# Gathering the expert rows v as four slots of 32 tokens and summing them on four column tiles

## The chip, the cores and the metric

The kernel runs on one core of one Trainium2 chip. The metric is device time in microseconds (us) of one execution. TensorE (PE) multiplies matrices and writes its results to PSUM. VectorE (DVE) and ScalarE (ACT) do elementwise work, GpSimd (POOL) issues the indirect gathers, and SyncE (SP) issues the plain loads. The engines run side by side and are held in step by semaphores.

## What is computed

The reference is a two-layer block over 512 tokens (256 context, 256 latent), 1024 channels, all in float32. Each layer is a mixer followed by a PEER feed-forward, and the PEER part is what the change touches. In short:

```python
def peer_ffn(h, w_q, keys, u, v):          # per block of 128 tokens
    q = (xb @ w_q).reshape(128, 8, 2, 128)
    s = einsum('thpd,phkd->thpk', q, keys)
    vals, idx = top_k(s, 16)               # for each half of the key
    cand = vals[:, :, 0, :, None] + vals[:, :, 1, None, :]   # 16 x 16 sums
    top_s, pos = top_k(cand, 16)           # 16 experts for each head
    e = take_along_axis(cidx, pos)         # their numbers, 0 to 16383
    g = softmax(top_s)
    act = gelu(einsum('thkd,td->thk', u[e], xb))
    return einsum('thk,thkd->td', g * act, v[e])
```

Each token has 8 heads with 16 experts each, so 128 rows of u and 128 rows of v (4 KB each) are fetched for it. Layer 0 does this for 512 tokens, layer 1 for the 256 latent ones: 6 blocks of 128 tokens, 768 gathers of u and 768 of v.

## The kernel before

Work goes in phases with a barrier between them: the even mixer, `peer(0, ...)` with 4 tiles of 128 tokens, the odd mixer, `peer(1, ...)` with 2 tiles, the last norm. In a PEER phase one tile has 8 heads `j` and 128 slots `s` (16 per head). All tiles but the last are one body in a hardware loop.

- POOL (L755, L764) alternates a gather of u and one of v. A gather fetches one row for each of 128 tokens, 512 KB. u runs `LAG` = 20 slots ahead of v. A gather of u waits until the dot product has freed its buffer (8 buffers, `dots_done`), a gather of v until PE has used its buffer (4 buffers, `v_added`). POOL issues in order, so a wait for one kind holds both.
- DVE (L962) takes the dot product of each u row with the token's activations, one slot at a time. Between the dots stand the 16 steps of `choice`, the top-k search for the head two further on. At a head's end come the first steps of gelu, and `weigh` (L937) makes the 16 weights, behind the second dot of the next head.
- ACT computes the tanh of gelu (L813) and turns each weight column into a diagonal 128x128 matrix (L831, `diag`). It copies queries and scores out of PSUM, and at a tile's end the sums (L845).
- PE (L1068) multiplies `diag` by the v rows: two products 128x128 by 128x512 for each slot, summed in PSUM over all 128 slots. Within a head it also makes the queries (L1022) and scores (L1033) of the head four further on. After head 6 it turns the next tile's activations into token order (`by_token`, L1040), on which DVE's first dot of that tile waits.

A float32 product appears as two MATMUL records in the trace, a transpose as one.

Of the kernel before, what the change touches and what calls it, by code (L numbers as in the profile page):

```python
# [22 lines left out]
P = 128  # L23
# [14 lines left out]
PH = 8  # L38
NK = 128
TOPK = 16  # L40
SLOTS = PH * TOPK
PIECE_J = 4
PIECES = 2 * N_MOD * KT // PIECE_J
MOD_RING = 2
U_RING, V_RING = 8, 4
LAG = 20
# [7 lines left out]
def offsets(spec):  # L54
# [12 lines left out]
    ("ident", P), ("ml_gate_b", 1), ("ml_head_g", ML_H), ("q_norm_g", Q_LORA // P), ("kv_norm_g", KV_LORA // P)])  # L67
CONSTS, N_CONSTS = offsets([
    ("chan_dft", 2, P), ("time_dft", 2, 2, SEG), ("rope_cos", SEG),
    ("rope_sin", SEG), ("rope_swap", QD), ("causal", 2, 2, SEG), ("pick", 2 * ML_H, P),  # L70
    ("iota", TOPK)])
# [101 lines left out]
def backbone(nc, hT0, cols_in, consts_in, mod_w, ev_in, ev_out, even_in, od, w_uq,  # L173
             w_uk, w_uv, od_out, peer_q, peer_keys, peer_u, peer_v, out):
    with ExitStack() as ctx:
# [21 lines left out]
        consts = sb("consts", [P, N_CONSTS])  # L197
# [10 lines left out]

        def const(name):
            return field(consts, CONSTS, name)  # L210
# [46 lines left out]
        even_w = esb("even_w", [P, N_EVEN])  # L257
        silu_t = esb("silu_tanh", [P, KT, 2])
# [68 lines left out]
        with nc.Block() as block:  # L327
            @block.sync
            def _(sp_eng):
# [13 lines left out]
                for c in range(7):  # L343
# [3 lines left out]
                    if c == 3:  # L347
                        sp_eng.dma_start(consts[:], consts_in).then_inc(consts_loaded, 16)
# [210 lines left out]
            def _(pe):  # L559
# [31 lines left out]
                for n, (kind, i, *rest) in enumerate(UNITS0):  # L591
# [24 lines left out]
                    else:  # L616
# [3 lines left out]
                        for tl in range(2):  # L620
                            for m in range(2):
                                last = pe.matmul(bank[:, 0:SEG], xw[:, 2 * s + tl, j, m * P:(m + 1) * P],
                                                 const("time_dft")[:, m, tl], start=(tl + m == 0),
                                                 stop=(tl + m == 2))
                    last.then_inc(unit0_out, 1)
                    if (kind, i) == ("proj", RG_H + 2):
# [3 lines left out]
                        for j in range(2):  # L630
                            for m in range(2):
                                last = pe.matmul(ps[:, 0, (2 * j + m) * 64:(2 * j + m) * 64 + 64],
                                                 const("chan_dft")[:, m], field(even_w, EVEN, "fn_w")[:, j],
# [31 lines left out]
        def peer(layer, first_token, tiles, late=None, ahead=None):  # L665
# [17 lines left out]
            v_rows, _ = view(weights, peer_free, V_RING, D)  # L683
            diag = psb("diag", [P, TOPK, P])
# [13 lines left out]
            expert = psb("expert", [P, PH, TOPK], I32)  # L698
            soft = psb("soft", [P, 2, TOPK + 4])
# [21 lines left out]
            diag_ready = psem("diag_ready")  # L721
            v_added = psem("v_added")
# [7 lines left out]
            q_ps, s_ps = ps[:, 4, 0:2 * P], ps[:, 5, 0:2 * NK]  # L730
            dve_steps = psem("dve_steps")
            norm = late and peer_norm(layer, late, 6)
            next_norm = ahead and ahead(4)

            def tokens_of(t):
                return bass.ds(t * P + first_token, P)
# [3 lines left out]
            with nc.Block() as block:  # L740
# [6 lines left out]
                def _(pool):  # L747
# [13 lines left out]
                    def gather_v(t, s):  # L761
                        pool.wait_ge(v_added, t * SLOTS + (s + 1 + SLOTS - V_RING))
# [1167 lines left out]
```

## Time and profile before

| | us |
|---|---|
| median of 3 runs | 2862.96 (2861.06 to 2864.89) |
| the profiled execution's own time | 2870.3 |
| its span, first to last instruction | 2868.5 |
| PE busy | 2306.9 (80%) |
| DVE busy | 1650.0 (58%) |
| POOL busy | 1453.2 (51%) |
| bytes moved by gathers | 805.40 MB of 913.22 MB |

The PEER phase of layer 0 runs from about 330 to 1785 us of the span, that of layer 1 from about 2115 to 2855. A busy share is an average; which engine paces a stretch is read from the waits. In the timeline a row gives the start, the busy time, the engine, the line, the operation and its tiles, how many instructions were merged, and in brackets the idle time before it with what ended it.

### The profile page before, as it was taken

What the parts mean: (1) busy time and instruction counts of PE and PEld (TensorE: products, weight loads), DVE (VectorE), ACT (ScalarE), POOL (GpSimd) and SP (SyncE); (2) the same over time, 40 slices, a digit from 0 to 9 for tenths busy, and PEclk for the clock granted to TensorE, in tenths of its full rate; (3) what the DMA queues carried; (4) which work ended last, traced back from release to release, by engine and by line L of the source; (5) the groups of instructions that cost most, each with busy time, mean ns of one, the idle gap of its engine ahead of it and who ended that gap; (6) DMA issues with size and microseconds to landing.
All of it is one profiled execution on the core that took longest, in us unless ns stands there. A gap on an engine that the chain in (4) does not pass through costs nothing. (4 is left out here: it accounts for less than half of the span.)

```text
span 2868.5 us, 26803 instructions
## 1 busy us (share of the span) xinstructions
PE 2306.9 (80%) x7296; PEld 1114.6 (39%) x7296; DVE 1650.0 (58%) x4025; ACT 565.5 (20%) x1497; POOL 1453.2 (51%) x1548
## 2 busy tenths in 40 slices
PE   7998848788788887887878887999865887888787
PEld 3445623333333333333333333555562333333333
DVE  3223486666666666666666652255658666666651
ACT  2561211111111111111111112134421111111112
POOL 0000066766666666667666773000016667667773
PEclk9998979999999999999999999999888999999998
DMA  8347399999999999999999997310049999999996
GB/s 361 147 179 304 120 340 382 395 379 382 359 379 392 389 375 364 381 397 383 376 397 383 400 396 274 143 59 1 27 187 354 376 388 391 384 392 377 401 408 213
DMA packets 231774, 913.22 MB, mean 318 GB/s; under 512 B 25537, under 2 KB 27713, under 8 KB 224833
## 3 DMA queue, kind: packets, MB, share of 16 engines
q0 software_dynamic: 221184, 805.40, 72.5%
q1 hardware_dynamic: 10432, 105.99, 9.2%
q8 instruction: 65, 1.06, 0.2%
q14 instruction: 93, 0.75, 0.1%
HBM read 910.25 MB, written 1.05 MB: 318 GB/s over the span
## 5 line engine op out<-in xcount | busy, mean ns | idle before, releaser
L1068 PE MATMUL banks<-weights,peer_diag 128*128 128x512 f32 x3072 | 1490.4, 617 | 464.1 <-DMA weights<-in_peer_v_dram,peer_expert 319.1
L962 DVE CUSTOM_DVE_ANT_0 peer_u_rows<-peer_u_rows,banks 128x1024 f32<-128x1024 f32 x768 | 937.4, 1221 | 644.2 <-DMA peer_u_rows<-in_peer_u_dram,peer_expert 590.3
L755 POOL DMA_INDIRECT peer_u_rows<-in_peer_u_dram,peer_expert x768 | 727.1, 947 | 814.6 <-issue 502.0
L1068 PEld LDWEIGHTS banks<-weights,peer_diag 128*128 128x128 f32 x3072 | 537.8, 191 | 1355.9 <-issue 892.8
L764 POOL DMA_INDIRECT weights<-in_peer_v_dram,peer_expert x768 | 721.3, 939 | 415.6 <-issue 191.9
L831 ACT ACTIVATE peer_diag<-cols,peer_weight 128x128 f32<-128x128 f32 x768 | 237.5, 388 | 11.6 <-PE banks L1068 11.0
L1022 PEld LDWEIGHTS banks<-peer_xs,weights 128*128 128x128 f32 x1536 | 182.9, 196 | 28.4 <-issue 19.1
L1022 PE MATMUL banks<-peer_xs,weights 128*128 128x128 f32 x1536 | 183.9, 279 | 9.0 <-ACT peer_xs L788 9.0
L793 ACT ACTIVATE peer_q<-banks 128x256 f32<-128x256 f32 x48 | 18.4, 384 | 680.3 <-PE banks L1022 680.3
L813 ACT ACTIVATE peer_gelu_t<-peer_gelu_t 128x16 f32<-128x16 f32 x48 | 10.4, 216 | 630.6 <-DVE peer_gelu_t L985 630.6
L601 PE MATMUL banks<-uT,weights 128*128 128x512 f32 x224 | 99.4, 602 | 4.7 <-ACT uT L156 4.7
L1598 PE MATMUL banks<-uT,weights 128*128 128x256 f32 (+3 forms) x304 | 95.9, 478 | 3.9 <-ACT uT L156 3.9
L1236 POOL COPY weights<-odd_work 32x512 f32<-32x512 f32 x8 | 4.5, 606 | 159.9 <-DVE odd_work L1460 159.9
L1598 PEld LDWEIGHTS banks<-uT,weights 128*128 128x128 f32 (+2 forms) x304 | 57.6, 190 | 41.9 <-issue 36.2
L576 PE MATMUL banks<-weights,silu 128*32 128x512 f32 x384 | 54.2, 690 | 18.3 <-DMA weights<-in_mod_w_dram 18.2
L601 PEld LDWEIGHTS banks<-uT,weights 128*128 128x128 f32 x224 | 43.3, 194 | 59.1 <-issue 58.1
L962 DVE DVE_READ_ACCUMULATOR2_ANT peer_dot<- 128x1 f32 x768 | 63.3, 82 | 0.0
L798 ACT ACTIVATE peer_scores<-banks 128x256 f32<-128x256 f32 x48 | 18.4, 384 | 225.6 <-PE banks L1033 225.6
L129 PE MATMUL banks<-squares,ones 128*128 128x256 f32 (+2 forms) x154 | 47.9, 450 | 17.3 <-ACT squares L123 16.2
L649 PE MATMUL banks<-uT,even_mixer 128*128 128x256 f32 x256 | 58.0, 390 | 3.6 <-issue 3.6
L649 PEld LDWEIGHTS banks<-uT,even_mixer 128*128 128x128 f32 x256 | 50.2, 197 | 10.9 <-issue 3.7
L948 DVE SCALAR_TENSOR_TENSOR hT<-banks,modc,hT 128x128 f32<-128x128 f32 x48 | 13.3, 343 | 69.5 <-PE banks L1049 69.5
(242 smaller groups left out, 1638.8 us busy)
## 6 DMA issues: line engine op xcount, KB each, us to landing
weights<-in_mod_w_dram SPq DMA_DIRECT2D x24, 2048.0 KB, 9.1
weights<-in_peer_q_dram SPq DMA_DIRECT2D x8, 2048.0 KB, 13.3
peer_u_rows<-in_peer_u_dram,peer_expert POOLq DMA_INDIRECT x768, 6.4
weights<-in_peer_v_dram,peer_expert POOLq DMA_INDIRECT x768, 6.4
weights<-in_od_dram SPq DMA_DIRECT2D x4, 2048.0 KB, 14.6
weights<-in_ev_in_dram SPq DMA_DIRECT2D x7, 1024.0 KB, 24.8
even_mixer<-in_ev_out_dram SPq DMA_DIRECT2D x1, 4096.0 KB, 14.0
weights<-in_od_out_dram SPq DMA_DIRECT2D x1, 4096.0 KB, 13.5
```

The lines of the kernel that those rows point to most:

```text
L129: pe.matmul(self.bank, ones, self.squares[:, d % 2, 0:self.tokens], start=(d == 0), stop=(d == self.blocks - 1)).then_inc(self.summed, 1)
L576: last = pe.matmul(rows_ps[i % 2][32 * q:32 * q + 32], silu[:, k], mod_ring[:, i % MOD_RING, k], start=(k < 4), stop=(k >= 4))
L601: last = pe.matmul(bank, w_in[:, i // 2, k, i % 2 * P:i % 2 * P + P], uT[:, k], start=(k == 0), stop=(k == KT - 1))
L649: last = pe.matmul(ps[:, BANK[unit % 4], 0:SEG], w_out[:, k, n * P:(n + 1) * P], mixT[:, k, segs[side]], start=(k == 0), stop=(k == KT - 1))
L755: pool.indirect_dma_start(out=u_rows[:, s % U_RING, :], out_offset=None, in_=peer_u[layer], in_offset=bass.IndirectOffsetOnAxis(ap=expert[ ...
L764: pool.indirect_dma_start(out=v_rows[:, s % V_RING, :], out_offset=None, in_=peer_v[layer], in_offset=bass.IndirectOffsetOnAxis(ap=expert[ ...
L793: act.activation(q_sb[:].rearrange("p a b -> p (a b)"), q_ps, ACT.Copy).then_inc(q_taken, 1)
L831: act.activation(diag[:, k], ident, ACT.Copy, scale=weight[:, j, k:k + 1]).then_inc(diag_ready, 1)
L962: dve.tensor_tensor_reduce(out=u_rows[:, r], in0=u_rows[:, r], in1=f_tok, scale=1.0, scalar=0.0, op0=ALU.mult, op1=ALU.add, accum_out=dot[ ...
L1022: last = pe.matmul(q_ps[:, half * P:half * P + P], w_q[hp // 4][:, k, hp % 4 * P:hp % 4 * P + P], xs[:, k], start=(k == 0), stop=(k == KT ...
L1068: last = pe.matmul(acc[:, half], diag[:, k], v_rows[:, r, half * 512:half * 512 + 512], start=(s == 0), stop=(s == SLOTS - 1))
L1598: last = pe.matmul(bank[0:rows, 0:size], w[:, k, i * P:i * P + rows], uT[:, k, tokens], start=(k == 0), stop=(k == KT - 1))
```

## The change

- A gather of v now fetches rows for 32 tokens and 4 slots (partition 32q+i holds slot 4g+c, token 32c+i at quarter q). Four gathers make a group that PE sums at once. The expert numbers and the weights have to be moved from token order into this order.
- PE does that with `move`: 16 products of `ident[:, 32c:32c+32]` with 4 columns of the source, for the weights of each head (`move_weights`) and for its expert numbers (`move_experts`). DVE copies the numbers out (`keep_experts`), and multiplies the moved weights by a 32x32 identity into `diag` (`spread_weights`). ACT no longer makes `diag`.
- For each group PE runs 8 products of a 128x32 `diag` with 128x512 v rows, one for each of 4 column tiles and 2 halves, in place of 8 products 128x128.
- The buffers for v go from 4 to 8, `LAG` from 20 to 24. PE waits for four landings ahead of a group, POOL for a group's end ahead of a v gather.
- The loops over tiles are written out. The constant table is split: the DFT part is loaded in the first phase, the rest in the odd mixer. `iota` moves into `cols`.

```diff
-U_RING, V_RING = 8, 4
-LAG = 20
+U_RING, V_RING = 8, 8
+QUADS = 4
+QROWS = P // QUADS
+LAG = 24
 ...
                     def gather_v(t, s):
-                        pool.wait_ge(v_added, t * SLOTS + (s + 1 + SLOTS - V_RING))
+                        at = s % 4 * 4 + s % TOPK // 4
+                        if s % TOPK == 0:
+                            pool.wait_ge(experts_moved, t * PH + s // TOPK + 1)
+                            pool.sem_inc(turn, 1)
+                        pool.wait_ge(v_added, (t + 1) * GROUPS + (s - V_RING) // 4 + 1)
                         pool.sem_inc(turn, 1)
                         pool.indirect_dma_start(
-                            out=v_rows[:, s % V_RING, :], out_offset=None, in_=peer_v[layer],
+                            out=v_rows[s % V_RING], out_offset=None, in_=peer_v[layer],
                             in_offset=bass.IndirectOffsetOnAxis(
-                                ap=expert[:, s // TOPK, s % TOPK:s % TOPK + 1], axis=0)
+                                ap=expert_q[:, s // TOPK, at:at + 1], axis=0)
                         ).then_inc(v_landed[s % V_RING], 16)
 ...
-                                act.activation(diag[:, k], ident, ACT.Copy,
-                                               scale=weight[:, j, k:k + 1]).then_inc(diag_ready, 1)
 ...
+                    def keep_experts(n, h):
+                        dve.wait_ge(experts_out, n + 1)
+                        dve.tensor_copy(expert_q[:, h], moved_ps).then_inc(experts_moved, 1)
+
+                    def spread_weights(t, j):
+                        dve.wait_ge(weights_out, t * PH + j + 1)
+                        if t * PH + j >= 2:
+                            dve.wait_ge(v_added, GROUPS + (t * PH + j - 1) * TOPK // 4)
+                        full = [P, TOPK, QROWS]
+                        dve.tensor_tensor(diag[:, j % 2], moved_ps.unsqueeze(2).to_broadcast(full),
+                                          col("eye").unsqueeze(1).to_broadcast(full),
+                                          ALU.mult).then_inc(diag_ready, 1)
 ...
                                 if k == 1 and j > 0:
                                     weigh(t, j - 1)
+                                if k == 4 and t * PH + j > 0:
+                                    spread_weights(*divmod(t * PH + j - 1, PH))
+                                if k == 7 and t * PH + j > 0 and (j < 7 or more):
+                                    keep_experts(t * PH + j + 1, (j + 1) % PH)
 ...
+                            move_weights(t, j)
+                            if j < 6 or more:
+                                move_experts(t * PH + (j + 2), t * PH + j + 1)
 ...
+                                for s in range(first, first + 4):
+                                    pe.wait_ge(v_landed[s % V_RING],
+                                               t * (16 * SLOTS // V_RING) + 16 * (s // V_RING + 1))
+                                if g == 0:
+                                    pe.wait_ge(diag_ready, t * PH + (j + 1))
                                 for half in range(2):
-                                    last = pe.matmul(acc[:, half], diag[:, k], v_rows[:, r, half * 512:half * 512 + 512],
-                                                     start=(s == 0), stop=(s == SLOTS - 1))
+                                    for c in range(QUADS):
+                                        last = pe.matmul(
+                                            acc[QROWS * c:QROWS * (c + 1), half], diag[:, j % 2, 4 * c + g],
+                                            v_rows[(first + c) % V_RING][:, half * 512:half * 512 + 512],
+                                            start=(first == 0), stop=(first == SLOTS - 4))
 ...
+                    def move(src):
+                        for q in range(QUADS):
+                            for c in range(QUADS):
+                                last = pe.matmul(moved_ps[QROWS * q:QROWS * (q + 1), 4 * c:4 * c + 4],
+                                                 ident[:, QROWS * c:QROWS * (c + 1)], src[:, q::QUADS],
+                                                 start=True, stop=True)
+                        return last
```

How the order of instructions changes is shown at two places. The first is PE within a head of a PEER tile. Before, these rows run from one slot's products to the next (L1068 is the product with `diag`, L1022 a query):

```order
L1066 REGISTER_ALU
L1068 MATMUL banks<-weights,peer_diag 128x512 x2
L1066 REGISTER_ALU
L1068 MATMUL banks<-weights,peer_diag 128x512 x2
L1022 MATMUL banks<-peer_xs,weights 128x128 x16
L1066 REGISTER_ALU
L1068 MATMUL banks<-weights,peer_diag 128x512 x2
```

In the changed kernel a head's end and the next head's start read so (L1098 is the product with `diag`, L1117 is `move`):

```order
L1098 MATMUL banks<-weights,peer_diag 32x512 x8
L1098 MATMUL banks<-peer_v_rows,peer_diag 32x512 x8
L1117 MATMUL banks<-peer_weight,cols 32x4 x16
L1117 MATMUL banks<-peer_expert_f,cols 32x4 x16
L1098 MATMUL banks<-weights,peer_diag 32x512 x8
L1046 MATMUL banks<-peer_xs,weights 128x128 x16
L1098 MATMUL banks<-peer_v_rows,peer_diag 32x512 x8
```

Both moves stand between the last group of a head and the first of the next. The second place is DVE around the fifth dot of a head, before (L962 is the dot, L892 and L893 a step of `choice`):

```order
L962 ISA peer_u_rows,peer_dot<-peer_u_rows,banks 128x1024
L962 ISA peer_dot 128x1
L892 MAX_INDEX peer_ids<-peer_vals,peer_scores 128x8
L893 MAX_INDEX peer_ids<-peer_vals,peer_scores 128x8
L962 ISA peer_u_rows,peer_dot<-peer_u_rows,banks 128x1024
```

and in the changed kernel (L981 is the dot, L949 `spread_weights`):

```order
L981 ISA peer_u_rows,peer_dot<-peer_u_rows,banks 128x1024
L981 ISA peer_dot 128x1
L949 TENSOR_TENSOR peer_diag<-banks,cols 128x512
L895 MAX_INDEX peer_ids<-peer_vals,peer_scores 128x8
L896 MAX_INDEX peer_ids<-peer_vals,peer_scores 128x8
L981 ISA peer_u_rows,peer_dot<-peer_u_rows,banks 128x1024
```

The product that builds `diag`, which waits for PE's move, now stands between the fifth and the sixth dot.

## Rows read from the trace of the kernel before

**Rows 1.** Costliest groups, the v products: busy, mean ns, idle before, releasers.
```profile
L1068 PE MATMUL banks<-weights,peer_diag 128*128 128x512 f32 x3072 | 1490.4, 617 | 464.1 <-DMA weights<-in_peer_v_dram,peer_expert 319.1
```

**Rows 2.** Timeline of POOL, tile 2: start, busy, what, idle before it.
```profile
1018.83 0.94 POOL L755 DMA_INDIRECT peer_u_rows<-in_peer_u_dram,peer_expert  x1 [0.30 <-issue]
1022.80 0.94 POOL L764 DMA_INDIRECT weights<-in_peer_v_dram,peer_expert  x1 [3.03 <-PE banks L1068]
```

**Rows 3.** Timeline of PE, the queries of two heads in succession.
```profile
1015.51 3.73 PE L1022 MATMUL banks<-peer_xs,weights 128*128 128x128 f32 x32
...
1059.67 3.73 PE L1022 MATMUL banks<-peer_xs,weights 128*128 128x128 f32 x32
```

**Rows 4.** Stretches: busy of PE, PEld, DVE, ACT, POOL, then clock, DMA share, GB/s.
```profile
1640.00:1700.00 60.00, 47.67 (x103) 16.88 (x102) 35.80 (x77) 6.40 (x22) 44.66 (x49) 1.00 1.03 419
```

**Rows 5.** Line L764, gathers of v: time from issue to landing.
```profile
DMA to landing us min/median/max: 4.1/6.4/7.9
```

**Rows 6.** Timeline of PE, first phase: 128x32 products on four column tiles, and small ones.
```profile
226.19 1.92 PE L576 MATMUL banks<-weights,silu 128*32 128x512 f32 x16
228.05 1.05 PE L565 MATMUL banks<-cols,mod_rows 128*128 128x2 f32 x8
233.30 3.64 PE L576 MATMUL banks<-weights,silu 128*32 128x512 f32 x16 [4.20 <-DMA weights<-in_mod_w_dram]
236.87 1.87 PE L565 MATMUL banks<-cols,mod_rows 128*128 128x2 f32 x8
```

**Rows 7.** Stretches around these products, columns as in rows 4.
```profile
226.00:230.00 4.00, 3.05 (x26) 1.52 (x25) 3.90 (x7) 0.60 (x1) 0.00 (x0) 1.00 0.97 365
233.00:240.00 7.00, 6.70 (x32) 2.86 (x36) 0.72 (x2) 0.60 (x1) 0.00 (x0) 0.50 1.00 424
```

**Rows 8.** Weight loads of PE by form, 9 to 320 us.
```profile
L565 PEld LDWEIGHTS banks<-cols,mod_rows 128*128 128x128 f32 x176 | 23.7, 210 | 25.9 <-issue 18.4 <-ACT mod_rows L365 7.5
...
L576 PEld LDWEIGHTS banks<-weights,silu 128*32 128x32 f32 x368 | 11.1, 119 | 43.8 <-issue 40.4 <-DMA weights<-in_mod_w_dram 2.9 <-ACT mod_rows L365 0.3
```

**Rows 9.** Timeline of PE, odd mixer: small transposes.
```profile
1928.29 0.43 PE L1631 MATMUL banks<-cols,weights 36*128 36x36 f32 x4
```

**Rows 10.** Timeline at the first dots: a gather of u that waits for a dot.
```profile
358.71 1.22 DVE L962 CUSTOM_DVE_ANT_0 peer_u_rows<-peer_u_rows,banks 128x1024 f32<-128x1024 f32 x1 [0.38 <-PE banks L1040]
359.86 0.08 DVE L962 DVE_READ_ACCUMULATOR2_ANT peer_dot<- 128x1 f32 x1
360.75 0.94 POOL L755 DMA_INDIRECT peer_u_rows<-in_peer_u_dram,peer_expert  x1 [1.29 <-DVE peer_dot L962]
...
383.03 1.23 POOL L764 DMA_INDIRECT weights<-in_peer_v_dram,peer_expert  x1 [0.30 <-issue]
```

**Rows 11.** Timeline of DVE, the step of `choice` behind the fifth dot.
```profile
1008.62 0.09 DVE L892 MATCH_VALUE_LOAD peer_ids<-peer_vals,peer_scores 128x8 f32 x1
...
1009.09 0.28 DVE L893 FIND_INDEX8 peer_ids<-peer_vals,peer_scores 128x8 uint32<-128x128 f32 x1
```

**Rows 12.** Costliest groups of DVE: a product of 128x512.
```profile
L922 DVE TENSOR_TENSOR peer_hot<-peer_pair_f,consts 128x512 f32<-128x512 f32 x48 | 33.3, 694 | 1.7
```

**Rows 13.** Waits of the whole trace: total us, times, longest.
```profile
DVE peer_u_rows L962 <- PE banks L1040: 45.3, 5, 11.5
DVE peer_weight L937 <- ACT peer_gelu_t L813: 35.9, 10, 9.1
```

**Rows 14.** Timeline of ACT, the copy that follows each tile's last sum.
```profile
741.45 1.08 ACT L845 ACTIVATE uT<-banks 128x512 f32 x2 [22.70 <-PE banks L1068]
1449.44 1.09 ACT L845 ACTIVATE uT<-banks 128x512 f32 x2 [22.23 <-PE banks L1068]
1777.48 1.09 ACT L845 ACTIVATE uT<-banks 128x512 f32<-128x512 f32 x2 [28.37 <-PE banks L1068]
2521.57 1.08 ACT L845 ACTIVATE uT<-banks 128x512 f32<-128x512 f32 x2 [22.52 <-PE banks L1068]
2849.72 1.08 ACT L845 ACTIVATE uT<-banks 128x512 f32<-128x512 f32 x2 [30.55 <-PE banks L1068]
```

More of the change, by code:

```diff
@@ L41 @@
 SLOTS = PH * TOPK
+GROUPS = SLOTS // 4
 PIECE_J = 4
@@ L682, in peer @@
             u_rows = psb("u_rows", [P, U_RING, D])
-            v_rows, _ = view(weights, peer_free, V_RING, D)
-            diag = psb("diag", [P, TOPK, P])
+            v_low, _ = view(weights, peer_free, 4, D)
+            v_high = psb("v_rows", [P, V_RING - 4, D])
+            v_rows = [v_low[:, r] for r in range(4)] + [v_high[:, r] for r in range(V_RING - 4)]
+            diag = psb("diag", [P, 2, TOPK, QROWS])
             xs = psb("xs", [P, KT, P])
@@ L730, in peer, with turn_ps @@
             q_ps, s_ps = ps[:, 4, 0:2 * P], ps[:, 5, 0:2 * NK]
+            moved_ps = ps[:, 6, 0:TOPK]
             dve_steps = psem("dve_steps")
[L732 removed]
+            norm = late and peer_norm(layer, late, 7)
             next_norm = ahead and ahead(4)
             def tokens_of(t):
[L736 removed]
+                return slice(t * P + first_token, (t + 1) * P + first_token)
+            def turn_ps(n):
+                return ps[:, 6 if n == 2 * tiles - 1 else 7, :]
             with nc.Block() as block:
@@ L779, in _ @@
                         gather_u(0, s)
-                    with pool.Fori(0, tiles - 1) as t:
-                        tile(t, True)
-                    tile(tiles - 1, False)
+                    for t in range(tiles):
+                        tile(t, t < tiles - 1)
                 @block.scalar
@@ L860, in _ @@
                                         lambda d, _: modc[:, layer, 3, d, 1:2])
-                    with act.Fori(0, tiles - 1) as t:
-                        tile(t, True)
-                    tile(tiles - 1, False)
+                    for t in range(tiles):
+                        tile(t, t < tiles - 1)
                 @block.vector
@@ L998, in _ @@
                         norm.dve_scale(dve, norm_steps)
-                    with dve.Fori(0, tiles - 1) as t:
+                    for n in range(2):
+                        keep_experts(n, n)
+                    for t in range(tiles):
                         dve.sem_clear(own)
-                        tile(Steps(dve, own), t, True)
-                    dve.sem_clear(own)
-                    tile(Steps(dve, own), tiles - 1, False)
+                        tile(Steps(dve, own), t, t < tiles - 1)
+                    spread_weights(tiles - 1, PH - 1)
                     if next_norm:
@@ L1087, in _ @@
                     by_token(0)
+                    for n in range(2):
+                        move_experts(n, 0)
                     for arrived in w_q_loaded:
                         pe.wait_ge(arrived, 16)
-                    with pe.Fori(0, tiles - 1) as t:
-                        tile(t, True)
-                    tile(tiles - 1, False)
+                    for t in range(tiles):
+                        tile(t, t < tiles - 1)
                     pe.wait_ge(sum_taken, tiles + 1)
@@ L1838, in lay_out @@
     put("ident", np.eye(P))
+    put("eye", np.tile(np.eye(QROWS), (QUADS, 1)))
+    put("iota", np.broadcast_to(np.arange(TOPK), (P, TOPK)))
     put("cond", np.stack([blocks_of(c_ctx), blocks_of(c[0])], 2))
```

124 lines of the change are left out of this document (69 added, 55 removed).

## The prediction

> **What bounds the kernel now.** I read the costliest groups first, then POOL's and PE's timeline in a PEER tile, then the waits at the tile borders. PE's v products are busy 1490.4 us and the engine still idles 464.1 us before them, mostly for landings [rows 1]: PE is full but is not the pacer. POOL's timeline shows the pacer: a gather is 0.94 us busy with 0.30 us before the next, whatever precedes it [rows 2], so 1.24 us each. In a stretch without queries the kernel runs at just that: 49 gathers in 60 us, 419 GB/s [rows 4]. A head has 32 gathers, so it cannot take less than 32 x 1.24 = 39.7 us. It takes 44.2 us between two queries [rows 3]. The reader is to see one gap of 3.03 us before a v gather, released by PE [rows 2]: the query (3.73 us [rows 3]) makes PE late, the four v buffers run out, and POOL, in order, holds the u gathers too. What could be won is thus 44.2 - 39.7 = 4.5 us a head, 48 heads, some 200 us at most, and none of PE's busy time as such.
>
> **PE's work for a group.** The four-way products have a counterpart in the first phase: 16 records 128x32 by 128x512 take 1.92 us where the granted clock is 1.00, and 3.64 us where it is 0.50 (2.4 and 1.2 GHz) [rows 6, 7]. That is exactly a group's 16 records. Four slots cost 4 x 1.94 = 7.8 us before (1490.4 / 768). So the query no longer hurts: a group is due every 9.94 us, and even 3.64 + 3.73 us fits in that.
>
> **Which clock.** After a group PE idles 9.94 - 3.64 = 6.3 us for the next landings (less where a query or score stands between). The row at 233.30 shows a group that starts after 4.20 us of idle time and runs at the low clock [rows 6, 7]. I take 3.64 us for groups 1 to 3 of a head. The Trainium skill (TensorE: Matmul & The Clock Gate, HAM oscillation) says the same of short bursts of products between waits for transfers: each burst starts at the lower clock; by the opposite, 1.92 us, a head would be 1.7 us shorter. The trace agrees with the page.
>
> **The new chain at a head's border.** This is the part that sets the time. `move_weights(j)` stands behind the last group of head j-1 on PE. `spread_weights(j)` stands behind the fifth dot of head j+1 on DVE, and u runs only 24 slots ahead. By POOL's order DVE is there when v slot 16j-1 has just been issued, and PE needs that slot's landing and product first. So DVE waits, its sixth dot (slot 16j+21) is late, and POOL's gather of u slot 16j+29, which reuses its buffer, waits. The gathers behind it, through v slot 16j+15, wait with it, and this slot is the last of the group ahead of the next move. The loop, in us:
> - 21 gathers from u 16j+29 to v 16j+15: 21 x 1.24 = 26.0
> - landing, 6.4 [rows 5], and 0.1 for PE to start
> - last group at the low clock, 3.64 [rows 6]
> - `move_weights`, M
> - wake of DVE 0.05, a product of 128x512 0.70 [rows 12], 0.05
> - `choice` behind the fifth dot, 1009.37 - 1008.62 = 0.75 [rows 11]
> - the sixth dot 1.24, and 0.81 until POOL starts (359.94 to 360.75) [rows 10]
>
> Sum: 39.75 + M, against POOL's own 39.7. `move_experts` and `keep_experts` lie inside it: DVE reaches the copy 5.4 us after the spread, PE's second move ends M later. DVE's own work fits too: it is 58% busy before, and the new steps add 1.1 us a head. POOL's extra wait per head and ACT's missing `diag` cost and give nothing: ACT is not waited for in this loop.
>
> **M.** A move is 16 products, 32 records, with 4 moving columns and 32 weight columns, four products in succession on one column tile. The trace has no such row. From above: 8 records with 128 weight columns take 1.05 us at the high clock and 1.87 at the low [rows 6], 0.11 and 0.22 each, so 32 take 3.7 or 7.2. From below: the loads of 32 columns are shorter, 119 against 210 ns mean [rows 8], and four might overlap as in the group: about 1.2. The nearest row in size is four small transposes in 0.43 us [rows 9], near 0.06 each at the high clock with a tail of 0.2: 2.2 us for 32. The weights here are narrower, the clock partly low. I take 2.5. By the Trainium skill (TensorEngine Tiling, Instruction Overhead) a product costs about 60 cycles however few its columns: M would be an estimated 0.8 to 1.6 us, and the whole 34 to 67 us less. The rows of 2-column products, 0.11 us each with 128 weight columns, are above that, so the sum stays with the rows.
>
> So a head takes 42.25 us where this loop holds.
>
> **Tile borders.** Two waits exist already: DVE's first dot of a tile waits for `by_token`, behind head 6 on PE (45.3 us in 5, up to 11.5), and `weigh` waits for a tanh that stands behind the tile's last sum on ACT (longest 9.1) [rows 13]. Both happen when DVE is ahead of v, and `LAG` 24 puts it four slots, 9.9 us, further ahead, while u still has 8 buffers. At the first: u slot 8 of the next tile is due 1.24 us after v slot 111, but the last group of head 6 ends 10.1 us after that slot. Transposes 1.5, dot 1.24, POOL 0.81 and small change: it comes 4.0 us after the group, and the u gather that the loop above puts at M + 3.6 = 6.1 comes at 4.0 + 10 x 1.24 = 16.4. That adds 10.3 us. At the second: copy and tanh 1.6, `weigh` 0.2, `choice` 0.75, dot 1.24, POOL 0.9 put u slot 26 at 4.7 us and slot 29 at 12.1 instead of 6.1: 6.0 more. A border costs 16.3 us over the loop; there are four.
>
> **The sum,** from tile ends [rows 14], against before:
> - First tile, layer 0. Two moves ahead of the first dot push it 3.7 us; four more u gathers paced by dots 5.7 us. First v at 392.4 for 383.03 [rows 10], v slot 15 at 432.4, head 0 ends at 442.5. Seven heads and the first border: 442.5 + 7 x 42.25 + 10.3 = 748.6, before 741.5: +7.1.
> - Two inner tiles: 8 x 42.25 + 16.3 = 354.3 each; before (1449.4 - 741.5) / 2 = 354.0: +0.6 for both.
> - Last tile: 6 x 42.25 + 6.0 = 259.5 to the end of head 5. Then u runs out and v alone is paced by landing and group, 6.4 + 3.64 + 0.9 us for every five slots from a group's last gather on, with one move and spread between: 61 us. 320.5, before 328.0: -7.5.
> - Layer 1: first tile +8.0 (same steps), last tile -7.6.
>
> Together +0.6 us on the profiled 2870.3. The median of the runs shown is 7.3 lower, 2862.96, so 2864 us.
>
> Edits at nothing: the written-out loops (a gather's gap is the same 0.30 in looped and unlooped tiles), and the split table, 1.3 MB less early and as much more in the odd mixer, where the page shows few DMA bytes. Were the second load exposed it would cost 3 us.
>
> **Rivals.**
> - *POOL's floor.* If PE's clock holds, or M is near 1.2 us and landings nearer 6, the loop falls under 39.7 and POOL paces: 42 head borders x (42.25 - 39.7) = 107 us less, 2757. For it: POOL does reach that pace [rows 4]. Against: idle PE gets the low clock [rows 7]. Half-way cases give 2760 to 2820.
> - *The move is as dear as a 128-column product (slower).* PE, head border. M = 5.9 between the clocks gives 42 x 3.4 = 143 more: 3007; at 7.2, 3061. It decides from M just above 2.5, where the sum passes the time before. For it: eight such records do cost 1.87 us at the low clock [rows 6]. Against: their weights are four times as wide.
> - *V buffers bind after all.* Landing 6.4, group 3.64 and 0.9 make 10.9 us of the 12.4 that five slots give; a landing of 7.9 [rows 5] makes it 12.4. With the maximum of four landings deciding, 1 to 3 us a head are possible: 2906 to 2990.
> - *The four tiles run in turn.* A group would take 16 x 0.43 = 6.9 us, 3.2 more in the loop: 2998. Rows 6 speak against it.
>
> **How the numbers follow.** The loop as worked out, within 1 us a head (42 us): 56 in 100, from 2822 to 2906. POOL's floor or half-way: 18. Dear move: 10. V buffers and longer landings: 12. Tiles in turn: 4. About 0.2%, 6 us, is what a measurement of this kernel can tell from no change. The likeliest case lies around the old time, 25 below, 7 within, 24 above. Faster: 25 + 18 = 43. Same: 7, put at 8. Slower: 24 + 26 = 50, put at 49. The range 2785 to 2945 leaves out half of the floor case and most of the dear ones. The best single number is 2864, but the sign is open, since 42 borders multiply each tenth of a microsecond in M or in a landing.
>
> **What would show it.** PE busy on L1098 far below 1490 us, granted clock near 0.5 to 0.7 in PEER tiles instead of 1.00. DVE's `diag` product (L949) waiting for PE's move several us in nearly every head; one POOL gap of 2.5 us a head before a u gather released by a dot, none before v gathers around the query. 42 us from one query to the next. L981 waiting about 20 us for the transposes at each tile border, and POOL 10 there. The forecast fails if a move's 32 records take other than 1.5 to 3.5 us, if a group in mid-tile takes 1.92 us, or if v gathers wait for PE.

## The result and the profile after

The changed kernel takes 2820.2 us (median of 4 runs, 2816.3 to 2821.0), the kernel before on the same chip 2863.9 us. The ratio is 0.984, 95% interval 0.981 to 0.986: 44 us less. The forecast was 2864 us, within a range that holds the measured time. The profiled execution has a span of 2818.3 us.

From the page: busy time and TensorE's granted clock in 40 slices, then the costliest groups (busy, mean ns of one | idle before, releasers).

```profile
PE 1597.2 (57%) x10368; PEld 828.7 (29%) x10368; DVE 1687.9 (60%) x4169; ACT 335.1 (12%) x729; POOL 1461.9 (52%) x1548
...
PEclk9998955676666666655666566999885666666566
...
L1098 PE MATMUL banks<-weights,peer_diag 128*32 128x512 f32 x1536 | 338.7, 1030 | 490.8 <-DMA weights<-in_peer_v_dram,peer_expert_q 490.8
L1098 PE MATMUL banks<-peer_v_rows,peer_diag 128*32 128x512 f32 x1536 | 300.3, 921 | 453.6 <-DMA peer_v_rows<-in_peer_v_dram,peer_expert_q 453.6
...
L949 DVE TENSOR_TENSOR peer_diag<-banks,cols 128x512 f32<-128x512 f32 x48 | 33.1, 690 | 419.0 <-PE banks L1117 419.0
...
L1117 PE MATMUL banks<-peer_weight,cols 128*32 128x4 f32 x1536 | 54.2, 188 | 72.1 <-DVE peer_weight L956 72.1
...
L1117 PEld LDWEIGHTS banks<-peer_weight,cols 128*32 128x32 f32 x1536 | 56.6, 138 | 127.5 <-issue 114.9
```

The two L1098 rows answer to [rows 1]: 1490.4 us of v products have become 639.0 us. The kernel gained 44 us while PE lost 851 us of work: PE did not pace it, and the experiments below show that the 44 us do not come from the smaller products either. The granted clock is now 5 to 7 tenths in the PEER phases, where it was 1.00 in [rows 4]. The L949 row is the new wait: DVE stands 419.0 us in all for the moved weights.

The waits of the whole trace (total us, times, longest):

```profile
DVE peer_diag L949 <- PE banks L1117: 419.0, 38, 17.3
...
POOL peer_u_rows L763 <- DVE peer_dot L981: 161.3, 112, 13.2
...
DVE peer_u_rows L981 <- PE banks L1064: 76.6, 4, 19.9
DVE peer_weight L956 <- ACT peer_gelu_t L825: 76.1, 10, 18.8
...
POOL peer_v_rows L777 <- PE banks L1098: 34.0, 27, 5.3
```

The rows of L981 and L956 answer to [rows 13]: 45.3 became 76.6 us and 35.9 became 76.1. Of all this only what reaches POOL costs time. A count over the 1536 gathers shows that: for each, the idle time before it beyond the usual 0.30 us, summed by place where it is over 0.15 us (my sums from the trace; "borders" are u slots 8 and 26 of a tile that is not a layer's first).

| POOL waits, us | v, in tiles | u, within heads | u, borders | a layer's first slots | last 16 v slots | all |
|---|---|---|---|---|---|---|
| before | 156 | 19 | 2 | 19 | 25 | 222 |
| after | 16 | 23 | 83 | 29 | 17 | 167 |

The old wait, v gathers held by late v products, is gone, 140 us. What took most of it back is the borders, 81 us, and the first slots, 10. The net is 55 us; single gathers that take 0.3 us longer than usual give back another 8. The spans differ by 50 us: 42 in the two PEER phases (first gather to last copy) and 8 outside them. These 8 can't be told from spread between runs: layer 0's first gather starts at 349.4 us before and at 343.9 after, and between 343.8 and 351.4 in the traces of the experiments; the stretch between the two phases takes 349.7 and 346.2 us, and 344.3 to 350.3 there.

One head border in mid-tile, in the timelines of POOL, PE and DVE (start, busy, what, idle before):

```profile
1199.42 0.93 POOL L777 DMA_INDIRECT peer_v_rows<-in_peer_v_dram,peer_expert_q  x1 [0.30 <-PE banks L1098]
...
1213.59 0.94 POOL L763 DMA_INDIRECT peer_u_rows<-in_peer_u_dram,peer_expert  x1 [0.81 <-DVE peer_dot L981]
...
1205.58 3.64 PE L1098 MATMUL banks<-peer_v_rows,peer_diag 128*32 128x512 f32 x16 [6.49 <-DMA peer_v_rows<-in_peer_v_dram,peer_expert_q]
1208.96 1.31 PE L1117 MATMUL banks<-peer_weight,cols 128*32 128x4 f32 x32
...
1199.95 0.08 DVE L981 DVE_READ_ACCUMULATOR2_ANT peer_dot<- 128x1 f32 x1
1210.30 0.69 DVE L949 TENSOR_TENSOR peer_diag<-banks,cols 128x512 f32<-128x512 f32 x1 [10.27 <-PE banks L1117]
...
1211.58 1.20 DVE L981 CUSTOM_DVE_ANT_0 peer_u_rows<-peer_u_rows,banks 128x1024 f32<-128x1024 f32 x1
```

Read it as the loop of the prediction. The head's last v gather is issued at 1199.42. Its group starts at 1205.58 and ends at 1209.22 (1205.58 + 3.64), the move ends at 1210.27, 1.05 us behind the group. The spread ends at 1210.99, the sixth dot starts at 1211.58, and POOL's u gather at 1213.59 has waited 0.81 - 0.30 = 0.51 us. From v gather to u gather that is 14.2 us; the prediction had 16.25.

### The profile page after: what moved, and what is told of

Read it like the earlier page. It is cut to its first block and busy times, and to the rows that moved or that the text cites. A ratio compares the mean times of both kernels' runs of the same rounds, so it can differ in the third digit from the quotient of the medians.

```text
span 2818.3 us, 30603 instructions
## 1 busy us (share of the span) xinstructions
PE 1597.2 (57%) x10368; PEld 828.7 (29%) x10368; DVE 1687.9 (60%) x4169; ACT 335.1 (12%) x729; POOL 1461.9 (52%) x1548
## 3 DMA queue, kind: packets, MB, share of 16 engines
HBM read 910.26 MB, written 1.05 MB: 323 GB/s over the span
## 5 line engine op out<-in xcount | busy, mean ns | idle before, releaser
L981 DVE CUSTOM_DVE_ANT_0 peer_u_rows<-peer_u_rows,banks 128x1024 f32<-128x1024 f32 x768 | 934.0, 1219 | 124.5 <-PE banks L1064 76.6
L1098 PE MATMUL banks<-weights,peer_diag 128*32 128x512 f32 x1536 | 338.7, 1030 | 490.8 <-DMA weights<-in_peer_v_dram,peer_expert_q 490.8
L1098 PE MATMUL banks<-peer_v_rows,peer_diag 128*32 128x512 f32 x1536 | 300.3, 921 | 453.6 <-DMA peer_v_rows<-in_peer_v_dram,peer_expert_q 453.6
L777 POOL DMA_INDIRECT peer_v_rows<-in_peer_v_dram,peer_expert_q x384 | 360.1, 938 | 145.8 <-issue 105.8
L777 POOL DMA_INDIRECT weights<-in_peer_v_dram,peer_expert_q x384 | 361.8, 942 | 121.1 <-issue 99.1
L949 DVE TENSOR_TENSOR peer_diag<-banks,cols 128x512 f32<-128x512 f32 x48 | 33.1, 690 | 419.0 <-PE banks L1117 419.0
L1098 PEld LDWEIGHTS banks<-peer_v_rows,peer_diag 128*32 128x32 f32 x1536 | 60.6, 142 | 647.6 <-issue 647.6
L1098 PEld LDWEIGHTS banks<-weights,peer_diag 128*32 128x32 f32 x1536 | 65.1, 157 | 631.1 <-issue 631.1
L1117 PE MATMUL banks<-peer_expert_f,cols 128*32 128x4 f32 x1536 | 54.3, 188 | 97.2 <-DVE peer_diag L949 95.5
L1117 PE MATMUL banks<-peer_weight,cols 128*32 128x4 f32 x1536 | 54.2, 188 | 72.1 <-DVE peer_weight L956 72.1
L1117 PEld LDWEIGHTS banks<-peer_weight,cols 128*32 128x32 f32 x1536 | 56.6, 138 | 127.5 <-issue 114.9
L1117 PEld LDWEIGHTS banks<-peer_expert_f,cols 128*32 128x32 f32 x1536 | 51.5, 138 | 100.3 <-issue 100.3
L981 DVE DVE_READ_ACCUMULATOR2_ANT peer_dot<- 128x1 f32 x768 | 63.1, 82 | 0.0
```

Of the source, the lines that this page charges most:

```text
L777: pool.indirect_dma_start(out=v_rows[s % V_RING], out_offset=None, in_=peer_v[layer], in_offset=bass.IndirectOffsetOnAxis(ap=expert_q[:, s ...
L949: dve.tensor_tensor(diag[:, j % 2], moved_ps.unsqueeze(2).to_broadcast(full), col("eye").unsqueeze(1).to_broadcast(full), ALU.mult).then_i ...
L981: dve.tensor_tensor_reduce(out=u_rows[:, r], in0=u_rows[:, r], in1=f_tok, scale=1.0, scalar=0.0, op0=ALU.mult, op1=ALU.add, accum_out=dot[ ...
L1098: last = pe.matmul(acc[QROWS * c:QROWS * (c + 1), half], diag[:, j % 2, 4 * c + g], v_rows[(first + c) % V_RING][:, half * 512:half * 512 ...
L1117: last = pe.matmul(moved_ps[QROWS * q:QROWS * (q + 1), 4 * c:4 * c + 4], ident[:, QROWS * c:QROWS * (c + 1)], src[:, q::QUADS], start=True ...
```

## The experiments

The kernel before ran beside each group of runs (medians 2864 to 2872 us). All ratios are to it.

**The loop runs through the slack that `LAG` leaves.** Theory A, from the trace after: the long waits come from u running 24 slots ahead with 8 buffers; with 20 they shrink.

```diff
-LAG = 24
+LAG = 20
```

> The changed kernel with LAG back at 20. Theory A (what is left is the loop over DVE's wait for the moved weights, about 1.0 us a head above POOL's 39.7, and the two stalls at each tile border, 12 and 8 us, both because u runs 24 slots ahead with 8 buffers): DVE reaches the spread of the weights four slots later, so it hardly waits; heads at 39.7 to 39.9 us, the border stalls at 0 to 4 us together. Time 42 x 1.0 + 4 x 16 + 2 x 6 = about 118 us less than the changed kernel's 2820: 2690 to 2720. Rival B (the longer lead of u is what gives the weights in time, and the change lives on it): weights are late for PE's first group, gathers of v wait for PE, 2820 or slower.

Measured: 2731.1 us (2728.8 to 2737.3), ratio 0.952 (0.950 to 0.954), 89 us less than with 24. Its L949 row and the longest POOL wait at a border:

```profile
L949 DVE TENSOR_TENSOR peer_diag<-banks,cols 128x512 f32<-128x512 f32 x48 | 33.1, 690 | 84.7 <-PE banks L1117 79.6
...
677.25 0.93 POOL L763 DMA_INDIRECT peer_u_rows<-in_peer_u_dram,peer_expert  x1 [4.66 <-DVE peer_dot L981]
```

DVE's wait for the move fell from 419.0 to 79.6 us. POOL waits 4.4 us (4.66 - 0.30) at u slot 8 and not at all at slot 26. In the count the borders fall from 83 to 15 us, u within heads from 23 to 0; v waits grow from 16 to 27. A is right in its cause; its number was 11 us too low, which is about what v gave back, and heads take 39.7 to 42.1 us where A said 39.7 to 39.9.

**The move's own length.** It was the term with the widest bounds. Its products are issued three times, with the same result.

```diff
+                        for _ in range(2):
+                            move(weight[:, j])
                         move(weight[:, j]).then_inc(weights_out, 1)
```

> The changed kernel with the weights of each head moved three times over (the same 16 products repeated twice more). Theory A (the move is a term of the loop at each head border, microsecond for microsecond): two more moves cost 2 x 1.05 us at the low clock in each of some 32 to 34 heads in which POOL waits for the loop: 2820 + 70, so 2880 to 2895. Rival B (the loop only just touches POOL's pace, the move hides in PE's idle time): within 10 us of 2820.

Measured: 2872.9 us (2863.2 to 2879.8), ratio 1.0017 (1.0001 to 1.0034), 53 us more than the changed kernel. Timelines of PE (one move at the high clock, one at the low) and of POOL behind the second:

```profile
526.93 2.08 PE L1117 MATMUL banks<-peer_weight,cols 128*32 128x4 f32 x96
...
1196.56 3.23 PE L1117 MATMUL banks<-peer_weight,cols 128*32 128x4 f32 x96
...
1203.12 0.94 POOL L763 DMA_INDIRECT peer_u_rows<-in_peer_u_dram,peer_expert  x1 [2.74 <-DVE peer_dot L981]
```

Ninety-six records take 3.23 us at the low clock and 2.08 at the high. From the group's end to the end of the move it is 1.89 us where the clock is high and 2.97 where it is low, 2.32 on the mean of 32 heads in mid-tile, against 0.95 in the changed kernel. The gap before the u gather is back (2.74 - 0.30 = 2.44 us), and those heads take 42.1 us on the mean, 40.9 before this edit. The prediction's own formula, 39.75 + M, gives 42.1 and 40.7. So the loop is real and the length of the move sets it, and the whole kernel with a move near the 2.5 us that I had assumed takes 2873 us, where I had forecast 2864. The time is 7 us below what A gave, which had reckoned with 2.1 us more in each move; it was 1.4.

**The granted clock.** Products whose results nothing uses fill PE's idle time, so that the groups run at the high clock.

```diff
+                                if g < 3 and more:
+                                    for _ in range(8 if g == 0 else 10):
+                                        pe.matmul(ps[:, 7, 0:3 * P], ident, weights[:, 4 * CHUNK:4 * CHUNK + 3 * P],
+                                                  start=True, stop=True)
```

> The changed kernel with idle time of PE filled in all tiles but the last of a layer: 8 or 10 products 128x128 by 128x384 into an unused bank follow the first three groups of each head. They compute nothing that is used. Theory A (the groups at 1.2 GHz are a term of the loop): the clock reads 1.00 there, a group takes 1.92 instead of 3.64 us, the move 0.85 instead of 1.05 to 1.3, and the loop falls below POOL's 39.7: heads at 39.7 instead of 40.7 in about 24 heads, and the first border stall shorter by about 2 us, 30 us less: 2785 to 2800. Rival B (the clock does not enter the time, since PE idles anyway): within 6 us of 2820. If the clock doesn't rise, PE is late and the time is above 2820.

Measured: 2813.2 us (2810.5 to 2819.1), ratio 0.981 (0.979 to 0.983), 7 us less than the changed kernel. PE's timeline (L1111 are the fillers, L1121 the moves):

```profile
1202.32 1.92 PE L1098 MATMUL banks<-peer_v_rows,peer_diag 128*32 128x512 f32 x16 [0.21 <-DMA peer_v_rows<-in_peer_v_dram,peer_expert_q]
1204.03 0.85 PE L1121 MATMUL banks<-peer_weight,cols 128*32 128x4 f32 x32
...
1216.32 3.84 PE L1046 MATMUL banks<-peer_xs,weights 128*128 128x128 f32 x32
1220.00 5.33 PE L1111 MATMUL banks<-weights,cols 128*128 128x384 f32 x16
1225.25 1.92 PE L1098 MATMUL banks<-peer_v_rows,peer_diag 128*32 128x512 f32 x16
```

The last group of a head and the move are 2.1 us shorter, and u waits within heads fall from 23 to 7 us, those at borders from 83 to 72. But v waits in tiles double, from 16 to 31. The last row shows a group that follows the query and the fillers without idle time before it: the filler now delays it. So in the tiles that the filler reaches, the low clock had cost some 26 us of 2820, and A's 20 to 35 us were not reached because the filler took 15 back. The times alone do not rule out the rival's "no change", since the runs of the two kernels overlap; the waits do.

**The buffers without the column tiles.** The kernel before, with 8 v buffers in place of 4 and the table split as in the change to make room. The 128x128 products, `diag` on ACT, the loops and LAG 20 stay.

```diff
-U_RING, V_RING = 8, 4
+U_RING, V_RING = 8, 8
```

> The kernel before with 8 buffers for v instead of 4 (and the split constant table, which makes the room); products, diag on ACT, LAG 20 and loops as before. Theory A (POOL's pace is the bound and the stall before was only the four buffers behind the query): the 3.0 to 3.9 us gap at the query goes in about 42 heads, heads at 39.8 to 40.5 us, time 2864 - 42 x 3.3 = about 2725, so 2700 to 2750: less than the changed kernel, without any change to the products. Rival B (PE's products at 36 us a head are too close to 39.7 and the column tiles give the gain): 2820 to 2864.

Measured: 2712.6 us (2708.7 to 2713.9), ratio 0.946 (0.944 to 0.947). This beats both kernels, by some 155 us (against the runs of before beside it) and 108 us. Its v products in the costliest groups, and POOL at the first border:

```profile
L1066 PE MATMUL banks<-weights,peer_diag 128*128 128x512 f32 x1536 | 737.0, 613 | 210.2 <-ACT peer_diag L829 109.7
L1066 PE MATMUL banks<-peer_v_rows,peer_diag 128*128 128x512 f32 x1536 | 728.5, 607 | 142.6 <-DMA peer_v_rows<-in_peer_v_dram,peer_expert 108.1
...
671.49 0.94 POOL L753 DMA_INDIRECT peer_u_rows<-in_peer_u_dram,peer_expert  x1 [5.21 <-PE banks L1066]
```

PE is busy 1465.5 us with the products, nearly as in [rows 1], and v waits in tiles are 0 all the same. Heads away from the borders take 39.7 to 40.5 us, POOL's own pace. What was late behind a query was never PE's total work, only four buffers' worth of room. The split table comes with the buffers and was not run alone, but of the 158 us between the two spans 152 lie in the PEER phases.

**LAG with the products of before.** Is the 89 us price of LAG 24 tied to the moves?

```diff
-LAG = 20
+LAG = 24
```

> The products of before, eight v buffers, LAG 24 in place of 20; the same kernel with LAG 20 took 2712.6 us. Theory A (the long waits at the tile borders come from LAG against eight u buffers, whatever computes the v products): the one border wait of about 5 us becomes about 12 us at u slot 8 and about 8 us at u slot 26, as in the changed kernel, 15 us more at each of four borders, and each layer's first v row comes 7 us later: 60 + 14 = 74 us more, 2775 to 2795 us. Rival (those waits come from the moves and the column tiles): within 10 us of 2712.6, and the border waits stay near 5 us. Under both, heads in mid-tile stay at 39.7 to 40.2 us, since no spread waits for PE here.

Measured: 2792.9 us (2790.8 to 2796.0), ratio 0.975 (0.972 to 0.977), 80 us more than with LAG 20. POOL at the first border:

```profile
685.25 0.93 POOL L753 DMA_INDIRECT peer_u_rows<-in_peer_u_dram,peer_expert  x1 [14.87 <-DVE peer_dot L960]
...
738.79 0.94 POOL L753 DMA_INDIRECT peer_u_rows<-in_peer_u_dram,peer_expert  x1 [7.73 <-DVE peer_dot L960]
```

The same two waits as in the changed kernel, u slots 8 and 26, with no move in the program. In the count the borders take 86 us, against 83 after and 20 with LAG 20. The rival falls: the border waits belong to LAG 24 with eight u buffers.

**Less LAG still,** 18 and 16, with the products of before:

> The products of before, eight v buffers, LAG 18 in place of 20 (2712.6 us with 20). Theory A: the border wait of about 5 us before the u gather falls to 0 to 1 us, since two fewer u slots stand ahead of v, 16 to 20 us less over four borders; each layer's first v row comes 2 x 1.24 us earlier at the start but the same number of gathers is left, so at most 5 us more is won: 2688 to 2700 us. Rival (a head's weights are now too late for its first product, which has 2.5 us less between the last dot of a head and its first v row): PE waits before the v products and v gathers wait for PE, 2712 us or more.

> The products of before, eight v buffers, LAG 16 in place of 20 (2712.6 us with 20): a head's first v row follows its last u row at once. Theory A: no border wait, and the chain from last dot to first product (weigh, gelu, diag, some 4 to 5 us against 1.24 us a gather) only delays PE, which eight v buffers cover: 2680 to 2700 us, heads in mid-tile 39.7 to 40.5 us. Rival (the eight buffers no longer cover it, since the query comes on top): v gathers wait for PE 1 us or more in each head, 48 us in all, 2720 to 2760 us.

Measured: 2710.6 us (2708.1 to 2712.9) and 2716.0 us (2711.7 to 2717.8). With 18 the border wait fell as A said, from 20 us in the count to 4, and yet the time stood still. Smaller waits came in its place: v in tiles 7 us, other u gathers 3, the last v slots 2, and single longer gathers 2. With 16, v gathers wait for `diag` and the products, up to 3.1 us in a tile's first head. A's numbers missed both times, by 11 and 16 us; LAG 18 and 20 can't be told apart.

**LAG 18 with the column tiles:**

> The changed kernel with LAG 18 in place of 24 (2731.1 us with 20, 2820.2 us with 24). Theory A (the loop through the move of the weights has 1.24 us more slack for each slot that LAG loses, and the border wait shrinks alike): the 4.4 us at u slot 8 fall to 0 to 1 us at four borders and heads stay at 39.7 to 40.5 us: 2705 to 2722 us. Rival (the spread weights now come too late for group 0 of their head, since gelu, move and spread together need more than the two slots left between the last dot and the first v rows): PE's group 0 and its buffers fall behind, v gathers wait 1 to 2 us in each head, 2760 us or more.

Measured: 2764.5 us (2758.5 to 2767.7), ratio 0.964 (0.961 to 0.967), 33 us more than with 20. The rival's number holds and its place does not: the border waits went as A said, and v gathers wait 5.1 to 5.9 us at the start of six heads, five of layer 0's last tile and one of layer 1's. That is 34 of 72 us in tiles (27 with LAG 20); the rest lies mostly in the tiles' first and last heads. Timelines of DVE, PE and POOL in one of them:

```profile
1493.40 1.12 DVE L967 SCALAR_TENSOR_TENSOR hT<-banks,modc,hT 128x128 f32<-128x128 f32 x4
...
1494.58 1.11 PE L1073 MATMUL banks<-cols,uT 128*128 128x128 f32 x4 [11.23 <-DVE hT L967]
...
1495.62 3.13 PE L1098 MATMUL banks<-weights,peer_diag 128*32 128x512 f32 x16
...
1499.61 0.94 POOL L777 DMA_INDIRECT weights<-in_peer_v_dram,peer_expert_q  x1 [5.97 <-DVE peer_dot L981]
```

In a layer's last tile PE turns the sums of earlier tiles (`turn`, L1073) ahead of the third group, and waits for DVE's `fold` (L967) to free the bank. DVE does `fold` behind the sixteenth dot. With u less far ahead, that dot comes later against v: PE stood 11.23 us. The group behind it ended at 1498.75, and POOL's v gather came 0.86 us later; the page names a dot as its releaser, but that dot had ended only 0.43 us before, and at the head border above a gather follows its dot after 0.81 us. To test this reading, `fold` alone is moved:

```diff
-                                if not more and k == 15 and 2 <= j < 2 * tiles:
+                                if not more and k == 3 and 2 <= j < 2 * tiles:
```

> The changed kernel with LAG 18 (2764.5 us), where the output sums of the tile before (`fold` in a layer's last tile) follow the fourth dot of a head instead of the sixteenth. Theory A (with LAG 18, `turn` stands on PE ahead of v slots 8 to 11 of a head and waits for `fold` of the head before, which DVE reaches only behind the sixteenth dot; six heads lose 5.2 to 5.9 us each there): those v waits go, 6 x 5.8 = 35 us less, 2725 to 2735 us. Rival (the weights, which come later with LAG 18, hold the groups and so the v gathers): the 6 us waits stay, within 6 us of 2764.5.

Measured: 2730.2 us (2728.4 to 2732.2), ratio 0.952 (0.949 to 0.955): 34 us less, as A said. PE's `turn` now stands there without a wait:

```profile
1473.72 0.60 PE L1073 MATMUL banks<-cols,uT 128*128 128x128 f32 x4
```

The wait was `fold`'s. The time is that of LAG 20, and 44 us of v waits in tiles remain, now mostly in a tile's last and first heads.

**The column tiles without the buffers.** The changed kernel with a ring of four and LAG 20.

```diff
-U_RING, V_RING = 8, 8
+U_RING, V_RING = 8, 4
-LAG = 24
+LAG = 20
```

> The changed kernel with the four v buffers of before and LAG 20 (with eight it took 2731.1 us): what the column tiles are worth alone. A group needs four rows at once and so fills the ring; none of the next four can be gathered until it is summed. Theory A (the buffers carry the whole gain, and the column tiles need them): per group 7.4 us from the first to the last of its gathers with the u gathers between, about 6.2 landing, 3.6 group and 0.4 wakes, 17.7 us for four slots against 9.94; 71 us a head, 48 heads, about 4150 us, with landings of 4.1 us (fewer transfers at once) still 3750. Rival (the shorter PE work makes up for it): below 2864 us.

Measured: 4296.2 us (one timed run). Timelines of POOL and PE:

```profile
1015.69 0.94 POOL L777 DMA_INDIRECT weights<-in_peer_v_dram,peer_expert_q  x1 [0.30 <-issue]
...
1026.38 0.94 POOL L777 DMA_INDIRECT weights<-in_peer_v_dram,peer_expert_q  x1 [8.50 <-PE banks L1098]
...
1021.90 3.64 PE L1098 MATMUL banks<-weights,peer_diag 128*32 128x512 f32 x16 [13.33 <-DMA weights<-in_peer_v_dram,peer_expert_q]
```

The group's fourth gather is issued at 1015.69, landed and begun 6.2 us later, summed 3.64 us after that, and the next group's first gather follows 0.84 us on. Each group costs POOL some 8.5 us of waiting, a head 73 to 77 us where A said 71. Summing four slots at once needs the deeper ring; it is no substitute for it.

All together, in us:

| v products | v buffers | LAG 18 | LAG 20 | LAG 24 |
|---|---|---|---|---|
| 128x128, one slot | 4 | | 2864 (before) | |
| 128x128, one slot | 8 | 2711 | 2713 | 2793 |
| four column tiles | 4 | | 4296 | |
| four column tiles | 8 | 2764 (fold early: 2730) | 2731 | 2820 (after) |

The buffers bring some 150 us, LAG 24 costs 80 to 89, the column tiles with their moves cost 18 at LAG 20 and 27 at LAG 24 (the written-out loops are in that difference and were not run alone). The count puts all of POOL's waits at 58 and 86 us for the two kinds of product at LAG 20, at 134 and 167 us at LAG 24. The 28 and 33 us between them lie within tiles, at v with LAG 20, at v and u with LAG 24. At LAG 20 some 6 us come back in each layer's last head, where v is alone (24.6 and 26.5 us against 28.8 and 28.5 with the old products); at LAG 24 nothing does (28.1 and 28.5 against 26.7 and 26.7). How much of the rest is the moves and how much is the wait of a group for four landings, no run tells.

## Why the prediction was off by 44 us

- **POOL's pace as the floor, PE's busy time worth nothing: right.** PE lost 851 us of products for 44 us; with the old products and eight buffers heads run at 39.7 to 40.5 us.
- **The group at the low clock, 3.64 us: right where the loop has it.** The last group of a mid-tile head takes 3.6 us on the mean. The prediction took 3.64 for groups 1 to 3, but the group right behind the query takes 2.57 us on the mean; it is not in the loop.
- **The new loop, its place and its chain: right.** DVE waits for the move 38 times in 48 heads, and POOL waits before u slot 16j+29, 0.2 to 1.9 us where 2.5 was forecast, and not at v gathers around the query. With the move three times as long a head and the whole followed the formula.
- **M, the length of `move_weights`, "I take 2.5": the step that failed.** It is 0.95 us on the mean of 32 heads in mid-tile, 1.05 where it runs at the low clock and 0.66 at the high one. The prediction's own sign of failure, a move's 32 records outside 1.5 to 3.5 us, came true: they take 0.85 to 1.31. A head takes 40.9 us, not 42.25. Over all 34 heads that are not at borders (mean 40.8) this makes 49 us. The other terms give 7 back, so the PEER phases take 42 us less than forecast; the rest of the 51 us by which the profiled times differ lies outside them, in the spread named above.

  I had scaled from products with 128 weight columns and from four transposes in 0.43 us [rows 6, 9]; neither has the 32 weight columns and 4 moving columns of the move. The 128-column products of [rows 6] move fewer columns, 2 for 4, and still cost 0.13 us a record at the high clock against 0.027, which points to the width of the weights; no run varies it alone. The lower bound of 1.2 us, from the loads of 32 columns [rows 8], was nearer, and it lies above what was measured.

  Thirty-two records take 1.31 us at the low clock (41 ns each) and 0.85 us at the high (27 ns each, the row at 1204.03). In the threefold move 64 more records add 1.92 us at the low clock and 1.23 at the high, 30 and 19 ns each, so part of the 27 and 41 is paid once for each move. The Trainium skill (TensorEngine Tiling, Instruction Overhead) says that a product costs about 60 cycles however few its columns. The trace comes near this for one whole move at the high clock (27 ns is 64 cycles of 2.4 GHz). It lies below it at the low clock (49 cycles of 1.2 GHz) and for the added records (46 cycles at the high clock, 36 at the low). The prediction had set that price aside. It had also put it at 34 to 67 us less, which is 42 times the whole move; 42 times the difference from 2.5 is 38 to 71 us.
- **The smaller terms.** Landing 6.3 us (median) for 6.4, dot 1.21 for 1.24, POOL's wake 0.81 as taken. The step of `choice` takes 0.58 for 0.75. Against this stands a gather that is 0.3 us longer about once a head, which the sum lacked. The start of a layer was mis-sized in two terms: the two moves put the first dot 2.4 and 1.6 us later, for 3.7 forecast, but four more u gathers paced by dots cost 8.3 us, for 5.7. From first gather to first v gather it is 44.3 us in layer 0, for 33.6 before and 43.0 forecast. POOL before (first line) and POOL and DVE after:

```profile
349.39 1.07 POOL L755 DMA_INDIRECT peer_u_rows<-in_peer_u_dram,peer_expert  x1 [348.94 <-issue]
...
343.94 1.07 POOL L763 DMA_INDIRECT peer_u_rows<-in_peer_u_dram,peer_expert  x1 [343.49 <-issue]
...
355.55 1.22 DVE L981 CUSTOM_DVE_ANT_0 peer_u_rows<-peer_u_rows,banks 128x1024 f32<-128x1024 f32 x1
...
388.19 0.94 POOL L777 DMA_INDIRECT weights<-in_peer_v_dram,peer_expert_q  x1 [0.30 <-DVE peer_dot L981]
```

- **Borders: right.** Heads 6 to 7 were given 42.25 + 10.3 = 52.6 us and took 52.2 to 54.0; the next was given 48.3 and took 48 to 49.6. M does not enter there. By the prediction's own terms `LAG` 24 costs 4 x 16.3 + 2 x 5.7 (four more u gathers at each layer's start) = 77 us, and the run that changes `LAG` alone in the kernel with the old products shows 80. PE, DVE and POOL at u slot 8 of one border, then DVE and POOL at u slot 26 of the next:

```profile
1021.65 3.64 PE L1098 MATMUL banks<-peer_v_rows,peer_diag 128*32 128x512 f32 x16 [6.31 <-DMA peer_v_rows<-in_peer_v_dram,peer_expert_q]
1025.22 1.41 PE L1064 MATMUL banks<-cols,peer_xs 128*128 128x128 f32 x8
...
1026.67 1.22 DVE L981 CUSTOM_DVE_ANT_0 peer_u_rows<-peer_u_rows,banks 128x1024 f32<-128x1024 f32 x1 [18.39 <-PE banks L1064]
...
1028.71 0.93 POOL L763 DMA_INDIRECT peer_u_rows<-in_peer_u_dram,peer_expert  x1 [12.47 <-DVE peer_dot L981]
...
1081.02 0.18 DVE L956 SCALAR_TENSOR_TENSOR peer_weight<-peer_gelu_t,peer_xg 128x16 f32<-128x16 f32 x1 [18.69 <-ACT peer_gelu_t L825]
...
1083.94 0.94 POOL L763 DMA_INDIRECT peer_u_rows<-in_peer_u_dram,peer_expert  x1 [8.72 <-DVE peer_dot L981]
```

DVE waits 18.39 us for the transposes (the prediction said about 20), POOL 12.2 us beyond its usual 0.30, and 8.4 at slot 26 of the next border.

- **The rivals.** The half-way cases of POOL's floor, 2760 to 2820, describe what came: M near 1 us, but u gathers still waiting 0.7 us a head. They had 18 in 100 together with the floor itself, too little for a term whose lower bound stood at 1.2. The dear move, binding v buffers and tiles in turn did not occur: v gathers wait 16 us in tiles in all, and the group's 3.64 us rules out turns.

## What to carry to other kernels

When an in-order queue of gathers paces a kernel and a burst on another engine makes it stall, try room first: deeper buffers alone were worth more than cutting the other engine's work by more than half. Look-ahead is not free when its own ring stays the same (no run here deepens the u ring): ask at every boundary which in-order instruction the extra slots make early, and what stands behind its wait. And where one unseen small instruction is multiplied by 40 loops, take its bounds from rows of its own width in both dimensions.

## What was unexpected of the hardware

- Thirty-two records of 128x32 weights with 4 moving columns take 0.85 us at 2.4 GHz and 1.31 us at 1.2 GHz, a factor of 1.5, where the group of 128x512 has 1.92 and 3.64, a factor of 1.9. One record is shown with 188 ns on the mean, far more than the 27 ns that each adds to the move, though four products in succession go to one and the same column tile. The profile models the ends of products, so how many are really under way at once is not shown.
- Filling PE's idle time kept the granted clock high (0.82 on the mean against 0.71). The filler itself got in the way of a group after the query, and of 26 us won 15 were lost.
